# Order of the TensorE products around two compressions, the forget logits and the bonus in a three-block network

## The diff under test

It reorders products of TensorE and makes none more or fewer. The 16 products of the keys' compression stand one by one behind the 16 products of the last two `rgx` tiles; the 16 of the values' compression are laid four ahead of the r gates, one behind each r gate, and two behind each i gate. The second scores move ahead of the i gates. Each forget logits product follows the value projection's product of the same tokens, and the bonus is made in two halves behind the last two products of `FO3`. The waits move with them.

```diff
@@ -577,10 +577,25 @@
                 for m in range(MT):
                     tokens(m, B[m][:, 0:NKW], chunk(KW_S, NKW), slice(0, NKW)).then_inc(S["kwvw_done"], 1)
                 pe.wait_ge(loaded[RGX_S], first_of_two)
+
+                def compress(v, some):
+                    for i in some:
+                        at = 448 + v * NG * NB
+                        mm = nc.tensor.matmul(B[1][:, at:at + NG * NB], w1_c[:, v, i], z[:, v, i], start=i == 0, stop=i == LP - 1)
+                    return mm
+
                 for i in range(CT):
-                    mm = features(B[2 + i // 2][:, i % 2 * T:(i % 2 + 1) * T], chunk(RGX_S, 512), slice(i * P, (i + 1) * P))
-                    if i % 2:
-                        mm.then_inc(S["rgx_done"], 1)
+                    if i == 2:
+                        pe.wait_ge(S["z_ready"], was("z_ready") + 1)
+                        pe.wait_ge(S["qk_copied"], was("qk_copied") + 12)
+                        pe.wait_ge(mem["w1_loaded"][0], weights)
+                    for c in range(KC):
+                        mm = nc.tensor.matmul(B[2 + i // 2][:, i % 2 * T:(i % 2 + 1) * T], chunk(RGX_S, 512)[:, c, i * P:(i + 1) * P], ht[:, c, :],
+                                              start=c == 0, stop=c == KC - 1)
+                        if c == KC - 1 and i % 2:
+                            mm.then_inc(S["rgx_done"], 1)
+                        if i >= 2:
+                            compress(0, [(i - 2) * KC + c])
                 pe.wait_ge(S["qk_ready"], was("qk_ready") + 1)
                 for m in range(MT):
                     b0, b1 = (B[4], B[5]) if m == 0 else (B[7], B[0])
@@ -590,18 +605,10 @@
                         t = nc.tensor.transpose(b1[:, v * P:(v + 1) * P], qk[:, m, 8 + 2 * v:10 + 2 * v].rearrange("p g d -> p (g d)"), ident)
                     t.then_inc(S["qk_transposed"], 1)
 
-                def compress(v):
-                    pe.wait_ge(mem["w1_loaded"][v], weights)
-                    for i in range(LP):
-                        at = 448 + v * NG * NB
-                        mm = nc.tensor.matmul(B[1][:, at:at + NG * NB], w1_c[:, v, i], z[:, v, i], start=i == 0, stop=i == LP - 1)
-                    return mm
-
-                def lru_gates(g):
-                    for i in range(CT):
-                        mm = nc.tensor.matmul(B[2 + i // 2][:, i % 2 * T:(i % 2 + 1) * T], wri[:, g, i], cv[:, i], start=True, stop=True)
-                        if i % 2:
-                            mm.then_inc(S["lru_gates_done"], 1)
+                def lru_gate(g, i):
+                    mm = nc.tensor.matmul(B[2 + i // 2][:, i % 2 * T:(i % 2 + 1) * T], wri[:, g, i], cv[:, i], start=True, stop=True)
+                    if i % 2:
+                        mm.then_inc(S["lru_gates_done"], 1)
 
                 def rg_gate(b):
                     for i in (2 * b, 2 * b + 1):
@@ -663,18 +670,22 @@
                                                 yb[:, m, 2 * k:2 * k + 2].rearrange("p h d -> p (h d)"), ident)
                     t.then_inc(S["yb_transposed"], 1)
 
-                pe.wait_ge(S["z_ready"], was("z_ready") + 1)
-                compress(0)
                 pe.wait_ge(S["qkt_ready"], was("qkt_ready") + 2)
                 score(0)
+                pe.wait_ge(mem["w1_loaded"][1], weights)
+                compress(1, range(4))
                 pe.wait_ge(mem["small_in"], weights * 9)
                 pe.wait_ge(S["cv_ready"], was("cv_ready") + CT)
-                lru_gates(0)
-                compress(1).then_inc(S["comp1_done"], 1)
-                pe.wait_ge(S["tr_ready"], was("tr_ready") + CT)
-                lru_gates(1)
+                for i in range(CT):
+                    lru_gate(0, i)
+                    compress(1, [4 + i])
                 pe.wait_ge(S["qkt_ready"], was("qkt_ready") + 4)
                 score(1)
+                pe.wait_ge(S["tr_ready"], was("tr_ready") + CT)
+                for i in range(CT):
+                    lru_gate(1, i)
+                    mm = compress(1, range(8 + 2 * i, 10 + 2 * i))
+                mm.then_inc(S["comp1_done"], 1)
                 pe.wait_ge(S["hid_ready"], was("hid_ready") + 1)
                 for v in range(2):
                     for g in range(NG):
@@ -1396,14 +1407,20 @@
 
             for s, uses, bank, done in ((FQ_S, 1, 4, S["fq_done"]), (FK_S, 0, 6, S["fk_done"]), (FV_S, 1, 0, S["fv_done"])):
                 pe.wait_ge(loaded[s], 16 * (DEPTH * uses + 1))
-                for m in range(0 if s == FV_S else 1, MT):
-                    if bank + m == 7:
-                        pe.wait_ge(S["params_ready"], 1)
-                    tokens(m, B[bank + m][:, :], chunk(s), slice(0, 512)).then_inc(done, 1)
+                if s == FV_S:
+                    continue
+                if bank == 6:
+                    pe.wait_ge(S["params_ready"], 1)
+                tokens(1, B[bank + 1][:, :], chunk(s), slice(0, 512)).then_inc(done, 1)
             pe.wait_ge(loaded[LORA_S], 16 * (DEPTH * 2 + 3))
             w = chunk(LORA_S, LORA_W)
             for m in range(MT):
-                mm = tokens(m, B[2][:, m * NH:(m + 1) * NH], w, slice(2 * LORA + P, LORA_W))
+                for c in range(KC):
+                    of = ht[:, c, m * P:(m + 1) * P]
+                    mm = nc.tensor.matmul(B[m][:, :], of, chunk(FV_S)[:, c], start=c == 0, stop=c == KC - 1)
+                    if c == KC - 1:
+                        mm.then_inc(S["fv_done"], 1)
+                    mm = nc.tensor.matmul(B[2][:, m * NH:(m + 1) * NH], of, w[:, c, 2 * LORA + P:], start=c == 0, stop=c == KC - 1)
             mm.then_inc(S["f_done"], 1)
             features(B[3][:, 0:T], w, slice(0, P))
             features(B[3][:, T:], w, slice(P, 2 * P)).then_inc(S["lora_done"], 1)
@@ -1661,14 +1678,19 @@
             for m in range(MT):
                 needs(f"Q{m}")
                 of_blocks(f"F5{m}", G[:, m], Q[:, m])
-            fox_last(3)
-            pe.wait_ge(S["rk_ready"], CT)
-            out = bank("BONUS")
-            for m in range(MT):
+            def bonus_of(m, out):
                 for i in range(CT):
                     at = m * NH + 2 * i
                     mm = nc.tensor.matmul(out[:, at:at + 2], rk[:, i, m * P:(m + 1) * P], const("head_pick"), start=True, stop=True)
-            end(mm)
+                return mm
+
+            pe.wait_ge(S["rk_ready"], CT)
+            item = ORDER.index("BONUS")
+            pe.wait_ge(*taken(item - 8))
+            fox_half(3, (2,))
+            bonus_of(0, B[item % 8])
+            end(fox_half(3, (3,)))
+            end(bonus_of(1, B[item % 8]))
             for m in range(MT):
                 needs(f"F5{m}", f"MV{m}", f"TA{m}")
                 for name, first_head in ((f"WU{m}", 0), (f"WV{m}", NH // 2)):
```

## The computation

```python
def hybrid_layer(x, ...):                       # two of them
    z = rms_norm(x, norm_g) @ w_in              # rg_x, rg_gate, q, k_c, v_c, k_s, v_s, k_w, v_w, gates
    y_a = rg_lru(causal_depthwise_conv(rg_x, conv_w, conv_b), ...) * silu(rg_gate)
    y_b = nsa(q, k_c, v_c, ...) * silu(nsa_gate)
    return x + concatenate([y_a, y_b]) @ w_out

def rg_lru(x, w_r, b_r, w_i, b_i, lam):         # 8 blocks of 64 channels
    r = sigmoid(einsum('bsnc,ncd->bsnd', xb, w_r) + b_r)
    i = sigmoid(einsum('bsnc,ncd->bsnd', xb, w_i) + b_i)
    ...

def compress_blocks(blocks, pe, w1, w2):        # 15 blocks of 32 tokens, 2 heads of 64; for keys and for values
    z = (blocks + pe).reshape(..., CMP_LEN * HEAD_DIM)
    return silu(z @ w1) @ w2                    # w1: 2048 x 128

def fox_mixer(p_fox, b_f, qn_w, kn_w):          # third layer
    q, k, v, f = split_cols(p_fox, (512, 512, 512, 8))
    log_f = log_sigmoid(f + b_f)                # f: the 8 forget logits of a token
    ...

bonus = sum(r_h * k_h * r_k, axis=-1, keepdims=True) * v_h     # rwkv7_mixer: a sum of 64 channels for each of 8 heads
...
x = x + hierarchical_moe(rms_norm_2(x, norm_ffn_w), ...)       # 64 experts of 1024 x 512 x 1024
```

## Baseline

| | |
|---|---|
| time, median of 3 runs | 1476.2 us (1476.05 to 1480.14) |
| the profiled execution | 1473.29 us, span 1471.5 us |
| busy, share of the span | PE 75%, PEld 54%, VectorE 23%, ScalarE 15%, GpSimd 5% |
| mean granted TensorE clock | 0.904 |
| chain that ended last | DMA of the experts' `w_down` 54%, PE L2347 4% |

### Profiler output for the unedited kernel

The page is one execution under the profiler, slowest core; times in us unless marked ns, Lnnn a source line. Parts: engine busy times, 40 slices in busy tenths (PEclk is TensorE's granted clock), DMA queues, the critical chain, the costliest instruction groups (busy, mean ns, idle before and its releaser), DMA issues.

```text
span 1471.5 us, 35657 instructions
## 1 busy us (share of the span) xinstructions
PE 1105.5 (75%) x15914; PEld 800.1 (54%) x15914; DVE 344.6 (23%) x997; ACT 215.9 (15%) x594; POOL 68.2 (5%) x119
## 2 busy tenths in 40 slices
PE   6999999999999879875666556655665566656665
PEld 4886578654886757654444444444444444444443
DVE  2553236420574452111110111011101110111111
ACT  1162106310152111100000000000000000000000
POOL 1100010000110110000000000000000000000000
PEclk9999999999999999988888888888889888988898
DMA  8742234215110099999999999999999999999997
GB/s 285 265 138 94 89 114 172 87 57 188 58 58 4 4 398 417 425 428 428 428 428 428 428 428 430 429 428 428 428 429 428 428 429 428 429 428 428 429 427 318
DMA packets 69029, 463.41 MB, mean 315 GB/s; under 512 B 14789, under 2 KB 18278, under 8 KB 44390
## 3 DMA queue, kind: packets, MB, share of 16 engines
q1 hardware_dynamic: 64784, 459.76, 75.9%
q10 hardware_dynamic: 4182, 2.72, 0.7%
HBM read 461.41 MB, written 1.05 MB: 314 GB/s over the span
## 4 chain that ended last, share of the span: by engine, by line
DMA 54%; PE 8%; issue 1%; DVE 0%; ACT 0%; SPq 0%; POOLq 0%; DVEq 0%; POOL 0%
DMA weight_slots<-in_exp_w_down_dram 54%; PE bank L2347 4%; PE bank L2338 1%; PE bank L2330 1%; PE bank L2312 0%; PE bank L2298 0%; PE bank L2364 0%; ACT work_region L2268 0%; SPq L2182 0%; DVE normed_features L2469 0%; PE bank L2318 0%; DVE tokens L2547 0%; POOLq L2222 0%; DVE tokens L2532 0%; DVE tokens L2529 0%
## 5 line engine op out<-in xcount | busy, mean ns | idle before, releaser
L2338 PE MATMUL bank<-weight_slots,work_region 128*32 128x128 f32 x5120 | 182.6, 303 | 125.2 <-DMA weight_slots<-in_exp_w_up_dram 102.0
L2338 PEld LDWEIGHTS bank<-weight_slots,work_region 128*32 128x32 f32 x5120 | 157.1, 122 | 151.8 <-DMA weight_slots<-in_exp_w_up_dram 112.0
L2347 PE MATMUL bank<-weight_slots,work_region 128*32 128x256 f32 x1376 | 110.6, 475 | 88.4 <-DMA weight_slots<-in_exp_w_down_dram 86.8
L2338 PE MATMUL bank<-work_region 128*32 128x128 f32 x2560 | 93.0, 306 | 63.3 <-DMA work_region<-in_exp_w_up_dram 52.6
L2347 PEld LDWEIGHTS bank<-weight_slots,work_region 128*32 128x32 f32 x1376 | 57.4, 131 | 127.3 <-issue 83.9
L2338 PEld LDWEIGHTS bank<-work_region 128*32 128x32 f32 x2560 | 80.0, 124 | 77.1 <-DMA work_region<-in_exp_w_up_dram 57.7
L2268 ACT COPY work_region<-bank 128x256 f32<-128x256 f32 x64 | 23.8, 372 | 605.2 <-PE bank L2347 605.2
L2504 DVE TENSOR_SCALAR work_region<-work_region 128x128 f32<-128x128 f32 x128 | 38.6, 344 | 281.1 <-PE bank L2355 281.1
L534 PE MATMUL bank<-weight_slots,normed_features 128*128 128x512 f32 (+2 forms) x288 | 101.4, 509 | 2.6 <-DVE normed_features L792 2.6
L2347 PE MATMUL bank<-work_region 128*32 128x256 f32 x672 | 58.9, 504 | 46.8 <-DMA work_region<-in_exp_w_down_dram 45.5
L2515 DVE TENSOR_TENSOR work_region<-work_region,bank 128x128 f32<-128x128 f32 x64 | 23.9, 374 | 286.9 <-PE bank L2338 286.9
(11 more groups left out here) (429 smaller groups left out, 1212.2 us busy)
## 6 DMA issues: line engine op xcount, KB each, us to landing
weight_slots<-in_exp_w_up_dram SPq DMA_DIRECT2D x43, 2048.0 KB, 41.1
weight_slots<-in_exp_w_down_dram SPq DMA_DIRECT2D x43, 2048.0 KB, 40.7
weight_slots<-in_exp_w_gate_dram SPq DMA_DIRECT2D x43, 2048.0 KB, 41.7
work_region<-in_exp_w_gate_dram SPq DMA_DIRECT2D x21, 2048.0 KB, 41.8
work_region<-in_exp_w_up_dram SPq DMA_DIRECT2D x21, 2048.0 KB, 40.8
work_region<-in_exp_w_down_dram SPq DMA_DIRECT2D x21, 2048.0 KB, 40.6
weight_slots<-in_w_in_dram SPq DMA_DIRECT2D x16, 2048.0 KB, 9.9
weight_slots<-in_w_out_dram SPq DMA_DIRECT2D x6, 2048.0 KB, 8.5
```

Of the source, the lines that this page charges most:

```text
L2338: mm = nc.tensor.matmul(B[bank][BLK * j:BLK * (j + 1), 0:P], x[:, c], w[u][:, c, j * P:(j + 1) * P], start=c == 0, stop=c == KC - 1, tile_ ...
L2347: mm = nc.tensor.matmul(B[7][BLK * j:BLK * (j + 1), 0:256], hidt[u][:, BLK * k:BLK * (k + 1)], w_down[u][:, k, j * 256:(j + 1) * 256], sta ...
```

## On the chip

The kernel needs nearly the same time, 0.44% less.

The changed kernel takes 1473.18 us (median of 14 runs, 1468.92 to 1479.08); the kernel before, run beside it, 1479.47 us (14 runs, 1476.05 to 1485.26). The ratio is 0.9956, 95% interval 0.9940 to 0.9972: faster by some 6 us.

A forecast was written before the change was run, and what follows sets the result against it. TensorE was taken as the limit until the scan. Gains of 2.3 us (first layer), 0.8 (second), 2.7 (logits) and nothing (bonus) make 5.8, less about 0.4 for slow clock elsewhere: 1470.8 us, range 1466 to 1475.

The forecast's parts named there:

- thin products are not hidden among dense ones: Compression records laid among gates: each thin record goes on costing about 0.11 us for its weight load; no gain there.
- the logits: Dense records behind the logits: clock of 0.88 over 23.6 us loses about 2.9 us; 2.7 us counted as gain.
- the layers: Gates behind thin runs in the two hybrid layers regain clock: 2.3 us for the first layer, 0.8 for the second.
- laid among dense products, the thin ones leave no long thin stretch: Across the reordered products: mixing thin with dense products leaves no long thin stretch; the expected gain is the clock.
- what is given back: A slow clock that comes back elsewhere in the kernel: about 0.4 us taken off the counted gain of 5.8 us.
- The bonus: The bonus made in two halves behind the last `FO3` products: counted as gaining nothing.
- what is gained before the experts passes to the end one for one: Ahead of the expert weights' stream, which starts after the scan: TensorE's gain there should move the end one for one.

## Afterwards

### Why the prediction was right

**The cause.** The change is faster because TensorE keeps its full clock where long runs of thin products had cost it. Behind such a run, and sometimes still in it, the granted clock falls to half of 2.4 GHz (0.50 in the profile's rows), and dense products then stream at half speed: eight records of 256 columns took 3.66 us in place of 1.90. With the order of before left as it was and each thin product only made wider (120 or 128 columns in place of 30 or 8, by repeated columns), the runs lasted as long (3.73 us for 3.67), the clock behind them stayed at 1.00, and the kernel took 1468.43 us, ratio 0.9907 (0.9882 to 0.9932). The changed kernel itself: ratio 0.9956 (0.9940 to 0.9972), 1473.18 us for 1479.47. The prediction was 1470.8 us within 1466 to 1475, from a median of 1476.2; a gain of 5.4 us was forecast and 6.3 measured. That the sum came so near is in part luck: its terms missed in both directions, as told below, and the base of 1476.2 us, from three executions, lay 3.3 us under the median of 14.

**Right: thin products are not hidden among dense ones.** Forecast was that a thin product between dense ones goes on costing its weight load. Two records of 256 columns and two of 30 take 0.66 us laid together, and 2 x 0.216 + 2 x 0.109 = 0.65 us apart. One weight load fits under a dense record's stream, but a thin record's stream is too short to cover the next load. By the Trainium skill, TensorE: Matmul & The Clock Gate, section LDWEIGHTS (loading the stationary operand), a load takes P/1.2 ns for P columns, an estimate of 107 ns for 128. The trace agrees at full clock, with 109 ns a record (3.49 us for 32); at half clock a record took 209 ns (6.68 us for 32), so there the measurement decides.

**Right: the logits.** Forecast 2.7 us, measured 3.35: the third layer's projections take 52.01 us in all four traces that have the logits laid in or widened, and 55.35 to 55.37 in all four that have them thin and in a row. With only this part changed the kernel took 1476.75 us, ratio 0.9964 (0.9942 to 0.9986). The step was a little under-sized. I had read the loss from the clock of 0.88 over the dense records behind the logits (the row gives 2.8 us, not the 2.9 written), and there 2.7 us did come back, 20.8 us for 23.5. What was left out is the thin run itself: its last part ran at half clock too, at 0.80 over the run, which cost another 0.7 us.

**Right in kind, mis-sized: the layers.** With only the layers changed the kernel took 1473.21 us, ratio 0.9940 (0.9917 to 0.9963), some 5 to 12 us, where I had 3.1. For layer 2, forecast 0.8, measured 1.1 us, no more than that since ScalarE's tanh and the i gates' tail are waited for (0.56 and 0.59 us), as forecast; with the 1.5 us given back behind it (below), the layer ends 0.4 us later than before. For layer 1, forecast 2.3, measured between 0.6 us slower and 3.9 us faster, by the trace of before it is held against: in one of three traces of before, half clock lasted through gates, compression, gates and scores, and the stage took 38.2 us for 33.7 and 34.1. With only the layers changed that stage took 32.8 us, so the new order too has more than one outcome. I had one trace of before, 1473.29 us, and all but one (1473.97 us) of its timed executions are at 1476 to 1488. A first trace below all timed ones shows too little of what long thin runs can cost. How often the long stretch comes in timed executions is not shown, so the whole size of the layers' gain is not accounted for stage by stage.

**Open: the parts bring more than the whole.** The layers alone (0.9940) and the logits alone (0.9964) would together make 0.9904, 13 us by medians, and the whole change makes 0.9956, 6 us; its median, 1473.18 us, is that of the layers alone, 1473.21. The two series had different medians of the kernel before, 1481.57 and 1479.47 us; by the second the parts bring 9 us. The whole change has only the moved bonus beside these two parts, and that was never run alone. So either the bonus's new place costs some us or the two series can't be set against each other this closely. The traces don't decide it: from the mixer's block products to the experts' first read they take 74.7 and 72.8 us with the bonus moved, and 70.6 to 74.1 us without.

**Wrong: "laid among dense products, the thin ones leave no long thin stretch".** One is left: transposes, a short wait, the first scores, eight compression records and a wait of 0.72 us stand together ahead of the r gates. In layer 1 both traces of the changed kernel fall to half clock right behind it (0.54 over 4.86 us, eight gate records and eight thin ones) and end the stage at 34.3 us. In layer 2 the clock behind the same stretch stays at 1.00 in both, so the stretch alone doesn't decide it, and what else does was not found. With wide products in the old order the stage ends at 30.5 us in layer 1, and in layer 2 at 30.5 for 31.1. In the traces these two differences, 3.8 and 0.6 us, are most of what the wide kernel has gained over the changed one by the third layer (5.1 us).

**Under-sized: what is given back.** I allowed 0.4 us. Later in layer 2 the clock fell for longer than before, in and behind 32 records of 15 columns, in all four traces with changed or widened layers: 51.4 or 51.5 us for 49.9, so 1.5 us lost. The bonus, forecast at nothing, shows no gain: TensorE idled 1.4 and 0.6 us ahead of it in the two traces of the changed kernel, with nothing in the profile that it waits for, and in no trace with the bonus in its old place does a wait stand directly ahead of it. But two of the three traces of before idle 0.94 us one product earlier, and such waits stand elsewhere in the mixer's block products in every trace, so that this one is the change's doing was not shown.

**Right, as far as shown: what is gained before the experts passes to the end one for one.** From the experts' sixth read to the end all eight traces take 930.7 to 931.2 us. Between their first and sixth reads lie 24.8 to 27.8 us, 2.1 us apart in traces of the kernel before alone, so a single trace can't show a gain of a few us arriving whole.

### What to carry to other kernels

A run of products with few columns costs its weight loads wherever it stands; laying it among dense products doesn't hide them, it only keeps the clock up. Look at the granted clock behind each thin run, and try the cheap remedy first: widen the thin products until their columns stream for nearly as long as the next load (here 120 or 128 columns in f32, the only widths tried), which left the order and its waits alone and gained more than the reordering: 1468.43 us for 1473.18, or 13 us under its runs of before where the reordering has 6. Take more than one trace of the kernel before when it scatters by more than the change should bring.

### What the runs showed of the hardware that was not expected

- Useless columns pay. Repeating 30 columns four times cost 0.06 us in a run of 3.67 us and gave back 1.8 us in the eight dense records behind it.
- At half clock the weight loads slow down too, if the low clock reaches them: 32 thin records took 6.68 us for 3.49. In the first trace the thin runs of the layers had 0.92 or more and lost little, and so it looked as if thin runs were immune; but the logits' run had 0.80 there, and 31 loads took 4.22 us for 3.54.
- The half clock stayed from 71.5 to 87 us in one trace of before, where thin products, a wait and scores follow each other, though the gates in between were dense: eight records of 256 columns did not bring it back.
- TensorE's idle time with no releaser moves about: 1.9, 1.6 and 1.6 us ahead of the same block products in three traces of before, and other such waits of 0.9 to 1.5 us stand in only some of them. What makes it was not tried.
